# Gathering 32 instead of 16 tokens of the second group in a hybrid decoder step

## The chip, the cores and the metric

The kernel is one inference step of a one-layer hybrid decoder, in fp32, on one core of a Trainium2 chip. The metric is device microseconds of one execution. Before the change the median of three runs is 3455.68 us (3449.02 to 3456.92).

## What is computed

A step takes 512 new prompt tokens and 8 sample tokens (one new token for each of 8 sequences with a past) through one layer of width 2048:

```python
x = x + concat(diff_attention(h), ssd_scan(h)) @ w_out       # h = rmsnorm(x)
x = x + cross_attention(rmsnorm(x), memory) @ wo_x
x = x + peer(rmsnorm(x))

def peer(t):                          # 16384 experts; u_tab, v_tab: (16384, 2048)
    s = top16 of each half key, for each of 8 heads
    eid, g = top16 of the 256 sums, softmax of them          # 8 x 16 = 128 experts a token
    act = gelu(t . u_tab[eid])
    return sum over the 128 experts of g * act * v_tab[eid]
```

The output is the layer's result for both kinds of tokens, the new attention keys and values, the convolution and SSD states, and the memory keys and values. The change touches mostly how `peer` is done.

## The kernel before

**Two groups, one stream of stages.** The tokens go through the layer in two groups: group 0 holds 256 prompt tokens and the 8 samples (264 columns), group 1 the other 256 prompt tokens. For each group the stages follow one another: attention (qkv projections and heads, nine iterations), *prepare* (dt, B and C of the SSD part), *pairs* (the SSD heads), *out*, cross-attention (*mem*), *wo*, and the query projections and key selections of PEER (*peer*). Weight tiles of 1 MiB come through a ring of four, loaded by SyncE in one fixed order (the `for t in range(N_TILES)` loop). All orders are written out by hand: each engine has its own stream, and they meet by semaphores.

**PEER in two ways.** For the 256 prompt tokens of group 0 and the first XT = 16 of group 1, only the chosen experts are fetched. A *row* s is one indirect DMA by POOL (`rows_pool`, L2326) that gathers 128 expert rows of 2048 numbers, 1 MiB, into one of four row buffers; VectorE (`row_dve`) then multiplies and sums it against the tokens (up, L2276) or adds it, weighted, to the accumulator (down, L2288). POOL may gather row s once VectorE has used row s - 4. A block of 128 tokens needs 128 up rows and 128 down rows, XT tokens (spread over the 128 partitions, 128/XT copies) 2 XT rows: `ROWS = 4 * P + 2 * XT`, 544. Between blocks POOL stores and reloads the accumulator and the tokens. The other TD = 264 - XT = 248 columns, group 1's remaining tokens and the 8 samples, are computed densely over all 16384 experts: 128 up tiles (`up_pe`, L2340; 16 matmuls, 32 instructions, 1 MiB each), GELU on ACT (L2349), a multiplication by gates on VectorE (`gate_dve`, L2358), and 256 down tiles (`down_pe`, L2372; 8 matmuls, 16 instructions, 512 KiB each), which VectorE adds to the residual (`down_dve`, L2381; three banks).

**Where the rows stand.** VectorE's stream says after which piece of work how many rows come: `R_ATT` in each attention iteration of group 1, `R_SSD` in pairs, `R_OUT` in out, `R_CROSS`, `R_WO`, one in every second PEER head, then `R_SEL`, `R_GATE` and `R_LAST` in the gate stage. They sum to BEFORE = 211. The remaining rows are spread over the loop by `weight_of`:

```python
if st >= STEPS - 4:
    return 0.0
return 0.5 if st < EG or st >= STEPS - AHEAD else 1.0
```

**The gate stage** runs the first EARLY = 40 up tiles. Between them TensorE forms the dense gates, 4 columns at a time (*chunks*, NQ = TD/4 = 62; `gates_pe`, L2458, 8 instructions), from one-hot tiles made by VectorE (`highs_dve`, L2427; for the shared chunks both tiles) and ACT (`lows_act`, L2443 and L2446); ACT copies the result out (L2474), stores every fourth chunk, and the gates are loaded back by expert group (`gate_load`). The chosen experts of the gathered tokens of group 1 are sent across partitions by small DMAs after up tile 8 (`extra_choices`, 2 x 128/XT). A first pick (up tile 2) and a second pick (up tile 22), on VectorE, turn the selections of the two halves of group 1 into one-hot inputs (`FLAT`); the key selections of the second half run on VectorE in between.

**The loop** has 128 steps. Each has two down tiles; steps 8 to 95 also have an up tile, ahead by 32. In steps 2 to 9 VectorE makes the key selections of group 0's second block, and in step 10 its pick. SyncE loads up tiles into two buffers, down tiles into four. Its order around the start of the loop is: up tiles 2 to 38, down tiles 0 to 3, up tile 39, the gates of the first two expert groups:

```python
for j in range(2, EARLY):
    if j == EARLY - 1:
        for n in range(4):
            down_load(sp, n)
    up_load(sp, j)
    if j == EG:
        extra_choices(sp)
gate_load(sp, 0)
gate_load(sp, 1)
```

Before the loop the lines that the change touches are: `prepare_pe`, where dt's first product (semaphore s_dts) and second product (s_dt) lie around half a projection; `sample_keys_pe` (L801), which multiplies the samples by past keys that POOL fetched page by page; `wo_pe` (L1932); and SyncE's stores of the SSD and convolution states and loads of the memory keys, values and PEER keys during out.

Of the kernel before, what the change touches and what calls it, by code (L numbers as in the profile page):

```python
# [136 lines left out]
def decoder_step(nc, a):  # L137
    ctx = ExitStack()
    with ctx:
# [565 lines left out]
        s_dts = sem("s_dts")  # L705
# [203 lines left out]
        def prepare_pe(pe, gi):  # L909
# [6 lines left out]
            m.then_inc(s_dts, 1)  # L916
# [4 lines left out]
            if gi == 0:  # L921
                sample_new_pe(pe)
                sample_keys_pe(pe, 0)
# [54 lines left out]
        def prepare_act(act, gi):  # L978
# [12 lines left out]
            act.wait_ge(s_dts, gi + 1)  # L991
# [19 lines left out]
        def prepare_dve(dve, o, gi):  # L1011
# [12 lines left out]
            dve.wait_ge(s_dt, gi + 1)  # L1024
# [14 lines left out]
            for b in range(NB):  # L1039
# [3 lines left out]
                o.last(m) if b < NB - 1 else m.then_inc(s_dtn, 1)  # L1043
            been_read(dve, gi, "bc", 0, 3)
# [4 lines left out]
            for g in range(SG):  # L1049
# [3 lines left out]
                dve.tensor_copy(bnat[:, g, :, :].rearrange("p a b -> p (a b)"), ptr[:, 0:GT]).then_inc(s_bctc, 1)  # L1053
            if gi == 0:
                sample_new_dve(dve, o)

        def pairs_pe(pe, gi, i, proj, ssd):
# [44 lines left out]
            if gi == 0 and i == 0:  # L1102
                sample_keys_pe(pe, 1)
# [734 lines left out]
        def cross_b_pe(pe, c, proj, att):  # L1838
# [19 lines left out]
            quarter(2)  # L1858
            if att:
# [7 lines left out]
            quarter(3)  # L1867
            if att:
# [52 lines left out]

        def wo_pe(pe, gi):
# [3 lines left out]
            cols = COLS[gi]  # L1926
            for n in range(DC):
                tile = TILE[gi, "wo", n // 4, 0]
                open_use(pe, gi, "wo", n, 0, tile)
                for c in range(XH):  # L1930
                    k = (n % 4) * XH + c
                    m = pe.matmul(bank(cols, gi, "wo", n, 0), ring[:, tile % RING, k * P:(k + 1) * P], mix[:, c, 0:cols],  # L1932
                                  start=(c == 0), stop=(c == XH - 1))
                m.then_inc(s_tile, 1)
# [13 lines left out]
        XT = 16  # L1948
# [6 lines left out]
        AHEAD, GATED = EARLY - EG, 2 * EG  # L1955
# [55 lines left out]
        R_ATT, R_SSD, R_CROSS, R_WO = (1, 1, 1, 1, 2, 1), (1, 1, 2, 1), 4, 16  # L2011
        R_OUT = (2,) * DC
        R_SEL, R_GATE, R_LAST = 3, 1, 6
        OUT_END = AH * sum(R_ATT) + NP_ * sum(R_SSD) + sum(R_OUT)
        HEADS_END = OUT_END + XH * R_CROSS + R_WO + PH // 2
# [22 lines left out]
        def weight_of(st):  # L2038

            if st >= STEPS - 4:  # L2040
                return 0.0
            return 0.5 if st < EG or st >= STEPS - AHEAD else 1.0
# [11 lines left out]
        s_ul = [sem(f"s_ul{k}") for k in range(2)]  # L2054
# [275 lines left out]
        def up_pe(pe, j):  # L2330

            pe.wait_ge(s_ul[j % 2], 16 * (j // 2 + 1))
# [692 lines left out]
```

## Time and profile before

| | us |
|---|---|
| median of 3 runs | 3455.68 |
| profiled execution, its own time | 3453.45 |
| its span in the profile | 3451.8 |
| TensorE busy | 3218.6 |
| VectorE busy | 2204.7 |
| ACT busy | 559.7 |
| POOL busy | 771.6 |

The mean granted TensorE clock is 0.971 of full speed. In the trace the gate stage runs from 1578.8 us (first up tile) to 1955.5 us (first down tile), the loop from there to 3448.2 us. The profile names engines PE (TensorE's matmuls), PEld (its weight loads), DVE (VectorE), ACT (ScalarE), POOL (GpSimd) and SP (SyncE); L2340 is line 2340 of the kernel. A line of the chain of waits is one link of the work that ended last: either busy time of an engine, or the DMA or wait that released the next.

### The profile page before, as it was taken

How to read it: one execution, taken by the hardware profiler on the slowest of the kernel's cores; microseconds unless marked ns; L12 is line 12 of the kernel's file. 1: busy time of each engine (PE TensorE's matmuls, PEld its weight loads, DVE VectorE, ACT ScalarE, POOL GpSimd, SP SyncE). 2: the span in 40 equal slices, each digit the busy share in tenths (PEclk: the TensorE clock that was granted, in tenths of full speed). 3: DMA queues.
4: the chain of work that ended last, by engine and by line, in shares of the span. 5: the costliest groups of instructions: out<-in, count | busy, mean ns of one | idle time of the engine just before them, and what ended most of it. 6: DMA issues, size and time to landing. Idle time of an engine off the chain costs nothing.

```text
span 3451.8 us, 41019 instructions
## 1 busy us (share of the span) xinstructions
PE 3218.6 (93%) x15788; PEld 2784.4 (81%) x15788; DVE 2204.7 (64%) x3783; ACT 559.7 (16%) x1325; POOL 771.6 (22%) x688
## 2 busy tenths in 40 slices
PE   8998989999999887679989898999999999999999
PEld 6875778777787776557888787999999999999888
DVE  3234654177887976788876597566666566666664
ACT  2222210202332311113456100000000000000000
POOL 0102210001332333411321233222222222222331
PEclk9999999999999999899999999999999999999999
DMA  4539874437898989874889989999999999999996
GB/s 182 187 117 342 301 269 151 162 139 271 352 404 301 397 353 414 310 280 167 311 302 319 354 322 382 419 419 419 418 418 417 391 419 418 417 419 418 372 400 264
DMA packets 226003, 1131.91 MB, mean 328 GB/s; under 512 B 24850, under 2 KB 68082, under 8 KB 116866
## 3 DMA queue, kind: packets, MB, share of 16 engines
q0 software_dynamic: 93776, 631.45, 46.0%
q1 hardware_dynamic: 98962, 481.57, 35.9%
q10 hardware_dynamic: 33072, 16.27, 1.6%
q8 instruction: 126, 2.06, 0.2%
q14 instruction: 67, 0.55, 0.0%
HBM read 1093.54 MB, written 35.64 MB: 327 GB/s over the span
## 4 chain that ended last, share of the span: by engine, by line
PE 71%; DVE 13%; DMA 10%; issue 3%; ACT 2%; SPq 1%; POOL 0%; POOLq 0%; DVEq 0%; another core or an unknown queue 0%; ACTq 0%
PE pst L2340 22%; PE pj L2372 22%; PE pj L346 20%; DVE wide L2288 3%; DMA gs<-in_peer_u,arena 2%; DVE gs L2276 2%; DMA out_ssm_s<-arena 2%; DMA ring<-in_w 1%; DMA arena<-in_down 1%; DMA gates<-mix 1%; PE pj L1932 1%; DMA ring<-in_up 1%; PE pov L2458 1%; PE ptr L2458 1%; DVE arena L777 1%
## 5 line engine op out<-in xcount | busy, mean ns | idle before, releaser
L2340 PE MATMUL pst<-hb,ring 128*128 128x248 f32 x4096 | 888.4, 376 | 22.0 <-DMA ring<-in_up 18.1
L2340 PEld LDWEIGHTS pst<-hb,ring 128*128 128x128 f32 x4096 | 783.3, 192 | 103.4 <-DMA ring<-in_up 19.5
L2276 DVE CUSTOM_DVE_ANT_0 gs<-gs,wide 128x2048 f32<-128x2048 f32 x272 | 623.4, 2292 | 251.2 <-DMA gs<-in_peer_u,arena 246.5
L2288 DVE SCALAR_TENSOR_TENSOR wide<-gs,arena,wide 128x2048 f32<-128x2048 f32 x271 | 637.0, 2350 | 220.8 <-DMA gs<-in_peer_v,arena 213.8
L2326 POOL DMA_INDIRECT gs<-in_peer_v,arena x272 | 364.5, 1340 | 1017.7 <-DVE wide L2288 948.4
L2372 PE MATMUL pj<-arena 128*128 128x248 f32 x2560 | 558.6, 378 | 25.3 <-DVE xb L2381 17.4
L2372 PEld LDWEIGHTS pj<-arena 128*128 128x128 f32 x2560 | 493.9, 193 | 80.4 <-issue 18.9
L2326 POOL DMA_INDIRECT gs<-in_peer_u,arena x272 | 326.0, 1199 | 964.6 <-DVE arena L2276 785.1
L346 PE MATMUL pj<-hb,ring 128*128 128x256 f32 x2048 | 479.2, 388 | 3.8 <-DVE hb L278 1.6
L346 PEld LDWEIGHTS pj<-hb,ring 128*128 128x128 f32 x2048 | 391.4, 194 | 66.0 <-issue 10.1
L346 PE MATMUL pj<-gs,ring 128*128 128x264 f32 x1792 | 426.4, 391 | 3.0 <-DVE gs L278 2.0
L346 PEld LDWEIGHTS pj<-gs,ring 128*128 128x128 f32 x1792 | 337.1, 192 | 74.1 <-issue 18.5
L2372 PE MATMUL pj<-ring,arena 128*128 128x248 f32 x1536 | 328.9, 373 | 3.9 <-DMA arena<-in_down 3.3
L2372 PEld LDWEIGHTS pj<-ring,arena 128*128 128x128 f32 x1536 | 291.2, 190 | 36.2 <-DMA arena<-in_down 7.2
L346 PE MATMUL pj<-mix,ring 128*128 128x264 f32 (+1 forms) x1024 | 231.2, 389 | 15.7 <-DMA ring<-in_w 15.7
L346 PEld LDWEIGHTS pj<-mix,ring 128*128 128x128 f32 x1024 | 198.1, 194 | 48.1 <-DMA ring<-in_w 16.5
L2349 ACT ACTIVATE arena<-pst 128x248 f32<-128x248 f32 x80 | 30.2, 377 | 891.2 <-PE pst L2340 891.2
L2381 DVE TENSOR_TENSOR xb<-pj,xb 128x248 f32<-128x248 f32 x256 | 97.0, 410 | 103.4 <-PE pj L2372 103.4
L2427 DVE TENSOR_SCALAR arena<-con,arena 128x128 f32<-128x128 f32 x248 | 69.3, 351 | 55.9 <-PE pov L2458 31.6
L2349 ACT ACTIVATE ring<-pst 128x248 f32<-128x248 f32 x48 | 18.0, 377 | 492.3 <-PE pst L2340 469.1
L602 DVE SCALAR_TENSOR_TENSOR arena<-arena,par 128x264 f32<-128x264 f32 (+1 forms) x32 | 15.7, 489 | 106.2 <-ACT arena L542 105.6
L1932 PE MATMUL pj<-mix,ring 128*128 128x264 f32 (+1 forms) x256 | 60.2, 390 | 17.1 <-DVEq L307 16.1
(411 smaller groups left out, 2195.0 us busy)
## 6 DMA issues: line engine op xcount, KB each, us to landing
ring<-in_w SPq DMA_DIRECT2D x160, 1024.0 KB, 7.4
ring<-in_up SPq DMA_DIRECT2D x128, 1024.0 KB, 10.1
arena<-in_down SPq DMA_DIRECT2D x256, 512.0 KB, 11.1
mix<-gates SPq DMA_DIRECT2D x16, 992.0 KB, 15.2
gates<-mix ACTq DMA_DIRECT2D x15, 1024.0 KB, 8.3
xb<-in_cache_k POOLq DMA_DIRECT2D x16, 512.0 KB, 7.4
wide<-in_cache_k POOLq DMA_DIRECT2D x16, 512.0 KB, 7.6
xb<-in_cache_v POOLq DMA_DIRECT2D x16, 512.0 KB, 10.8
```

Source lines behind the costliest of these rows:

```text
L346: m = pe.matmul(bank(cols, gi, stage, i, j), ring[:, tile % RING, c * P:(c + 1) * P], src[:, c, 0:cols], start=(c == 0), stop=(c == DC - 1))
L777: o.step(dve.scalar_tensor_tensor(out=dst[:, 0:GT], in0=xraw[:, 3 - k:3 - k + GT], scalar=w(3 - k), in1=dst[:, 0:GT], op0=ALU.mult, op1=AL ...
L1932: m = pe.matmul(bank(cols, gi, "wo", n, 0), ring[:, tile % RING, k * P:(k + 1) * P], mix[:, c, 0:cols], start=(c == 0), stop=(c == XH - 1))
L2276: dve.tensor_tensor_reduce(out=row(s), in0=row(s), in1=hnat[:, :], scale=1.0, scalar=0.0, op0=ALU.mult, op1=ALU.add, accum_out=adot[:, n:n ...
L2288: dve.scalar_tensor_tensor(out=acc[:, :], in0=row(s), scalar=wexp[:, n:n + 1], in1=acc[:, :], op0=ALU.mult, op1=ALU.add).then_inc(s_used, 1)
L2326: pool.indirect_dma_start(out=row(s), out_offset=None, in_=a["peer_u"] if up else a["peer_v"], in_offset=bass.IndirectOffsetOnAxis(ap=whic ...
L2340: m = pe.matmul(pst[:, j % 2, 0:TD], ring[:, j % 2, c * P:(c + 1) * P], hb[:, c, XT:TA], start=(c == 0), stop=(c == DC - 1))
L2349: act.activation(slot(j // EG)[:, j % EG, :], pst[:, j % 2, 0:TD], ACT.Gelu).then_inc(s_gl, 1)
L2372: m = pe.matmul(sums(n), value_tile(n)[:, k * P:(k + 1) * P], slot(r)[:, k, :], start=(k == 0), stop=(k == EG - 1))
L2381: dve.tensor_tensor(xb[:, c, XT:TA], sums(n), xb[:, c, XT:TA], ALU.add).then_inc(s_ev, 1)
L2427: dve.tensor_scalar(highs[q % 3][:, i * P:(i + 1) * P], co("iota"), flat[:, 0, t:t + 1], flat[:, 2, t:t + 1], ALU.is_equal, ALU.mult).then ...
L2458: m = pe.matmul((ptr, pov)[q % 2][:, i * P:(i + 1) * P], lows[q % 3][:, i * P:(i + 1) * P], highs[q % 3][:, i * P:(i + 1) * P], start=True ...
```

## The change

XT becomes 32: 32 tokens of group 1 are gathered and 232 columns are dense. ROWS is 576, NQ 58, the first half has 24 chunks instead of 28, and 15 stored batches of gates become 14 and a rest as before; `extra_choices` issues 8 small DMAs instead of 16. BEFORE is 222: the first attention iteration of group 1 has 4 rows instead of 7, prepare 5 instead of none, out 30 instead of 32 (none after its last chunk), 3 stand ahead of cross-attention and 3 behind the FFN norm, wo has 13 instead of 16, and each of the 8 selections in the gate stage is followed by 4 instead of 3. In the loop the first ten steps weigh 0.25 (before: the first eight 0.5). The second pick moves from up tile 22 to 25. The up tiles of the gate stage are loaded in two halves, and down tiles 2 and 3 are loaded after the first group's gates. In prepare, dt's two products count on one semaphore, and for group 0 the products of the samples' new keys and of the first past page stand ahead of the B/C projection, those of the second page at prepare's end. The first three output tiles of wo do three of their four chunks during the last cross-attention iteration. SyncE's loads of memory keys, memory values and PEER keys are spread over out tiles 6, 10 and 13, and the stores of the two states move to peer tiles 1 and 4.

```diff
@@ prepare_pe, prepare_act: one semaphore for both products of dt
-            m.then_inc(s_dts, 1)
+            m.then_inc(s_dt, 1)
+            if gi == 0:
+                sample_new_pe(pe)
+                sample_keys_pe(pe, 0)
             project(pe, gi, "bc", 0, 3, H[gi], 0, DC // 2, cols)
...
             project(pe, gi, "bc", 0, 3, H[gi], DC // 2, DC, cols)
             if gi == 0:
-                sample_new_pe(pe)
-                sample_keys_pe(pe, 0)
+                sample_keys_pe(pe, 1)
...
-            act.wait_ge(s_dts, gi + 1)
+            act.wait_ge(s_dt, 2 * gi + 1)
@@ prepare_dve
-        def prepare_dve(dve, o, gi):
+        def prepare_dve(dve, o, gi, rows=(0,) * 5):
...
                 convolve(o, dve, gi, NP_ + j, bc[:, j, :])
-            dve.wait_ge(s_dt, gi + 1)
+                rows_dve(dve, o, rows[j])
+            dve.wait_ge(s_dt, 2 * gi + 2)
...
+            rows_dve(dve, o, rows[3])
             been_read(dve, gi, "bc", 0, 3)
...
+            rows_dve(dve, o, rows[4])
             if gi == 0:
                 sample_new_dve(dve, o)
@@ pairs_pe
-            if gi == 0 and i == 0:
-                sample_keys_pe(pe, 1)
@@ cross_b_pe
             quarter(2)
+            if not proj:
+                wo_part_pe(pe, 1, 0, 0, XH - 1)
+                wo_part_pe(pe, 1, 1, 0, XH - 1)
...
             quarter(3)
+            if not proj:
+                wo_part_pe(pe, 1, 2, 0, XH - 1)
@@ wo_part_pe (new), wo_pe
+        def wo_part_pe(pe, gi, n, c0, c1):
+            cols, tile = COLS[gi], TILE[gi, "wo", n // 4, 0]
+            if c0 == 0:
+                open_use(pe, gi, "wo", n, 0, tile)
+                pe.wait_ge(s_xoc, XH * gi + c1)
+            for c in range(c0, c1):
+                k = (n % 4) * XH + c
+                m = pe.matmul(bank(cols, gi, "wo", n, 0), ring[:, tile % RING, k * P:(k + 1) * P], mix[:, c, 0:cols],
+                              start=(c == 0), stop=(c == XH - 1))
+            if c1 == XH:
+                m.then_inc(s_tile, 1)
...
             for n in range(DC):
...
+                wo_part_pe(pe, gi, n, XH - 1 if gi and n < SB else 0, XH)
@@ constants and row counts
-        XT = 16
+        XT = 32
...
-        AHEAD, GATED = EARLY - EG, 2 * EG
+        AHEAD, GATED, LATE = EARLY - EG, 2 * EG, 2
...
-        R_ATT, R_SSD, R_CROSS, R_WO = (1, 1, 1, 1, 2, 1), (1, 1, 2, 1), 4, 16
-        R_OUT = (2,) * DC
-        R_SEL, R_GATE, R_LAST = 3, 1, 6
-        OUT_END = AH * sum(R_ATT) + NP_ * sum(R_SSD) + sum(R_OUT)
-        HEADS_END = OUT_END + XH * R_CROSS + R_WO + PH // 2
+        R_ATT, R_FIRST, R_PREP, R_SSD = (1, 1, 1, 1, 2, 1), (1, 1, 1, 1, 0, 0), (1, 1, 1, 1, 1), (1, 1, 2, 1)
+        R_NORM, R_CROSS, R_WO = 3, 4, 13
+        R_OUT = (2,) * 15 + (0,)
+        R_SEL, R_GATE, R_LAST = 4, 1, 6
+        OUT_END = sum(R_FIRST) + (AH - 1) * sum(R_ATT) + sum(R_PREP) + NP_ * sum(R_SSD) + sum(R_OUT)
+        HEADS_END = OUT_END + R_NORM + XH * R_CROSS + R_WO + R_NORM + PH // 2
...
-            return 0.5 if st < EG or st >= STEPS - AHEAD else 1.0
+            if st < LATE + PH:
+                return 0.25
+            return 0.5 if st >= STEPS - AHEAD else 1.0
@@ up_pe, up_load: the first 40 up tiles come in two halves
-            pe.wait_ge(s_ul[j % 2], 16 * (j // 2 + 1))
+            pe.wait_ge(s_ul[j % 2][0], 16 * (j // 2 + 1))
...
             for c in range(DC):
+                if c == DC // 2 and j < EARLY:
+                    m.then_inc(s_uh, 1)
+                    pe.wait_ge(s_ul[j % 2][1], 16 * (j // 2 + 1))
...
-            if j < 2:
-                sp.wait_ge(s_tile, LAST[N_TILES - RING + j])
-            else:
+            if j >= EARLY:
                 sp.wait_ge(s_u, j - 1)
-            sp.dma_start(ring[:, j % 2, :], a["up"][j]).then_inc(s_ul[j % 2], 16)
+                sp.dma_start(ring[:, j % 2, :], a["up"][j]).then_inc(s_ul[j % 2][0], 16)
+                return
+            for k in range(2):
+                if j < 2:
+                    sp.wait_ge(s_tile, LAST[N_TILES - RING + j])
+                else:
+                    sp.wait_ge(*((s_uh, UH + j - 1), (s_u, j - 1))[k])
+                n = slice(k * (D // 2), (k + 1) * (D // 2))
+                sp.dma_start(ring[:, j % 2, n], a["up"][j][:, n]).then_inc(s_ul[j % 2][k], 16)
@@ experts_sp
                 if j == EARLY - 1:
-                    for n in range(4):
-                        down_load(sp, n)
+                    down_load(sp, 0)
+                    down_load(sp, 1)
                 up_load(sp, j)
...
             gate_load(sp, 0)
+            down_load(sp, 2)
+            down_load(sp, 3)
             gate_load(sp, 1)
@@ place of the second pick, spread of the gate chunks
-        FLAT = {2: 0, 22: 1}
-        LAST_GATES = EARLY - 4
+        FLAT_B, LAST_GATES = 25, EARLY - 4
+        FLAT = {2: 0, FLAT_B: 1}
...
-                if k < 22:
-                    return NQ_HALF * min(max(k - 3, 0), 18) // 18
-                return NQ_HALF + (NQ - NQ_HALF) * min(k - 22, LAST_GATES - 22) // (LAST_GATES - 22)
+                if k < FLAT_B:
+                    return NQ_HALF * min(max(k - 3, 0), FLAT_B - 4) // (FLAT_B - 4)
+                return NQ_HALF + (NQ - NQ_HALF) * min(k - FLAT_B, LAST_GATES - FLAT_B) // (LAST_GATES - FLAT_B)
@@ SyncE's stream
-                if t == TILE[1, "out", 5, 0]:
-                    sp.wait_ge(s_ymix, 2 * NP_)
-                    sp.dma_start(a["ssm_p"].rearrange("s p t -> p s t"), hsave[:, :, :]).then_inc(s_hout, 16)
-                    sp.dma_start(a["conv_p"], tail[:, :, :]).then_inc(s_hout, 16)
-                if t == TILE[1, "out", 8, 0]:
+                if t == TILE[1, "out", 6, 0]:
...
+                if t == TILE[1, "out", 10, 0]:
                     sp.dma_start(vall[:, :, :], mv_d.rearrange("c p t -> p c t")).then_inc(s_mem_b, 16)
+                if t == TILE[1, "out", 13, 0]:
                     sp.dma_start(pks[:, :, :], a["keys"]).then_inc(s_keys, 16)
+                if t == TILE[1, "peer", 1, 0]:
...
+                if t == TILE[1, "peer", 4, 0]:
+                    sp.dma_start(a["conv_p"], tail[:, :, :]).then_inc(s_hout, 16)
@@ VectorE's stream, group 1
-                    attention_dve(dve, o, gi, g, g < AH, g > 0, *((R_ATT,) if gi and g else ()))
+                    attention_dve(dve, o, gi, g, g < AH, g > 0, *(((R_FIRST if g == 1 else R_ATT),) if gi and g else ()))
...
-                prepare_dve(dve, o, gi)
+                prepare_dve(dve, o, gi, *((R_PREP,) if gi else ()))
...
+                if gi:
+                    rows_dve(dve, o, R_NORM)
                 o.renew()
...
+                if gi:
+                    rows_dve(dve, o, R_NORM)
                 heads_dve(dve, o, gi)
```

## Rows read from the trace of the kernel before

**Rows 1.** The page: span; GB/s moved in each of 40 equal slices.
```profile
span 3451.8 us, 41019 instructions
...
GB/s 182 187 117 342 301 269 151 162 139 271 352 404 301 397 353 414 310 280 167 311 302 319 354 322 382 419 419 419 418 418 417 391 419 418 417 419 418 372 400 264
```
**Rows 2.** Windows: length; PE, PEld, DVE, ACT, POOL busy; clock; DMA share; GB/s.
```profile
1580.00:1900.00 320.00, 299.13 (x1597) 272.82 (x1597) 243.88 (x580) 165.91 (x360) 64.80 (x40) 0.97 0.80 287
1955.00:2091.00 136.00, 118.14 (x544) 105.52 (x544) 127.06 (x319) 4.76 (x8) 43.63 (x22) 0.94 0.85 324
2091.00:2700.00 609.00, 608.90 (x2899) 552.94 (x2900) 382.11 (x415) 16.98 (x45) 145.09 (x149) 1.00 1.01 418
2730.00:2740.00 10.00, 10.00 (x50) 9.09 (x49) 4.59 (x5) 0.38 (x1) 5.79 (x6) 1.00 1.04 235
3210.00:3414.00 204.00, 194.53 (x903) 171.97 (x902) 131.17 (x146) 0.22 (x1) 73.58 (x43) 0.98 0.97 383
```
**Rows 3.** The chain of waits in the loop: start us, us, what.
```profile
2091.10 9.39 PE pj L2372 x32
...
2301.29 6.69 PE pst L2340 x32
2307.98 6.69 PE pj L2372 x32
...
3204.89 20.29 PE pj L2372 x97
...
3431.78 16.39 PE pj L2372 x64
```
**Rows 4.** Waits of 2900 to 3000 us: total us, times, longest.
```profile
DVE wide L2288 <- DMA gs<-in_peer_v,arena: 38.7, 25, 3.2
```
**Rows 5.** DMA issues of 2200 to 2700 us: count, median us to landing.
```profile
gs<-in_peer_u,arena POOLq DMA_INDIRECT x118, 14.1
```
**Rows 6.** The chain in group 0, at 264 columns.
```profile
470.18 89.00 PE pj L346 x400
```
**Rows 7.** The chain in the gate stage.
```profile
1648.77 8.05 DMA ring<-in_up
...
1666.63 0.89 PE pov L2458 x8
...
1691.21 10.87 DMA ring<-in_up
```
**Rows 8.** The page: groups; busy us, mean ns of one; idle before, releaser.
```profile
L2288 DVE SCALAR_TENSOR_TENSOR wide<-gs,arena,wide 128x2048 f32<-128x2048 f32 x271 | 637.0, 2350 | 220.8 <-DMA gs<-in_peer_v,arena 213.8
...
L2427 DVE TENSOR_SCALAR arena<-con,arena 128x128 f32<-128x128 f32 x248 | 69.3, 351 | 55.9 <-PE pov L2458 31.6
```
**Rows 9.** Waits of TensorE, 3205 to 3450 us.
```profile
PE pj L2372 <- DMA arena<-in_down: 8.9, 8, 5.1
```
**Rows 10.** The chain before the first down pair.
```profile
1918.28 29.73 DMA gates<-mix
...
1948.08 4.54 DMA mix<-gates
```
**Rows 11.** Waits of TensorE, 1578 to 1956 us.
```profile
PE pov L2387 <- DVEq L2236: 7.3, 1, 7.3
```
**Rows 12.** The chain at group 1's first attention iteration.
```profile
849.21 2.29 DVE gs L2276
```
**Rows 13.** VectorE's timeline at the end of out.
```profile
1371.53 0.42 DVE L306 TENSOR_TENSOR xb<-pj,xb 128x256 f32<-128x256 f32 x1
...
1378.99 0.42 DVE L332 TENSOR_TENSOR arena<-arena 128x256 f32<-128x256 f32 x1
```
**Rows 14.** Waits of TensorE, 1385 to 1512 us.
```profile
PE pj L1932 <- DVEq L307: 16.1, 12, 2.1
```
**Rows 15.** Waits of TensorE, 235 to 300 us.
```profile
PE pj L801 <- DMA xb<-in_cache_k: 3.1, 1, 3.1
```
**Rows 16.** Slices of 3.5 us of the out stage, 1240 to 1380 us: GB/s.
```profile
GB/s 5 0 37 375 424 424 422 425 417 396 419 435 426 419 413 408 413 405 408 420 417 426 414 419 424 424 396 421 391 337 426 419 435 414 424 426 421 414 428 424
```

## The prediction before the run

> **What bounds the kernel now.** I read the page's slices first: from the 25th on the DMA engines move 417 to 419 GB/s in nearly every one [rows 1]. The table by stages comes second, since a mean over the span cannot choose between two busy parties: from 2091 to 2700 us TensorE is busy for 608.9 of 609 us, and the DMA share is 1.01 at 418 GB/s [rows 2]. Third the chain of waits: there it is nothing but up tile, down pair, up tile, down pair, each 32 instructions in 6.69 us [rows 3]. TensorE sets the pace, and the full step lasts 13.39 us.
>
> The waits say how near the second limit is. In 100 us of this stretch VectorE waits 25 times, 38.7 us in all, for a gathered row of the down table [rows 4], and a gather takes 14.1 us to land [rows 5]. A full step asks for 3.14 rows, one up tile, two half-size down tiles and 0.11 MiB of gates: 5.26 MiB, 412 GB/s over 13.39 us. (BEFORE is 211, so 333 rows lie in the loop, over step weights that sum to 106.) The 418 moved are 1.5% above that demand, and the waits show the surplus going into catching up.
>
> **What a column costs.** At 248 columns 32 instructions take 6.69 us, 209 ns each; at 264 columns 400 take 89.00 us, 222.5 ns [rows 3, 6]. That is 0.84 ns a column, so 196 ns at 232 columns: 6.27 us for 32, 12.53 us for a full step. Weights set no floor above it: the 8 instructions of a gate chunk, at 128 columns, take 0.89 us, 111 ns each [rows 7]. Over 8192 instructions TensorE saves 8192 x 13.4 ns = 110 us. Against it stand 32 rows more, 32 MiB or 80 us of transfer at 418 GB/s, and 32 x 2.45 us = 78 us of VectorE (a row is 2.35 us [rows 8], and I count 0.1 for the gap). The question is in which stage each falls.
>
> **The loop, full steps.** BEFORE becomes 222, so 354 rows stay in the loop; the weights now sum to 102.5, since the first ten steps count 0.25. A full step has 3.454 rows and asks for 5.567 MiB, 5.84 MB. At 418 GB/s that is 13.95 us, above TensorE's 12.53 and above the old 13.39. So the pace passes to the transfers: from the start of step 12 (2091) to step 95 (3205) [rows 3], 83 steps, 83 x 0.56 = **+47 us**. Between 2730 and 2740 the gathers change block (POOL reloads the accumulator) and the rate falls to 235 GB/s [rows 2]; today TensorE's pace hides it, afterwards (418 - 235) GB/s x 10 us = 1.8 MB are missing: **+4**.
>
> The Trainium skill, "DMA: Bandwidth & Descriptors", gives in its section "Measured" 425 GB/s for a core that streams alone, and says under "Where 436 GB/s comes from" that for transfers from HBM about 358 GB/s binds. The trace moves 418 for 600 us, so the second does not bind here; by the first a full step would be 13.74 us, an estimate, the +47 would be +29, and the time 3432.
>
> **The loop, first steps.** Today the stretch from 1955 to 2091 belongs to VectorE, busy 127 of 136 us; TensorE is busy 118 [rows 2]. Eight key selections and a pick stand there among 25 rows. With weights of 0.25 some 15.5 rows stand in the first twelve steps: 9.6 x 2.45 = 23.5 us of VectorE less, 112 left. TensorE's own work there is 8 x 6.27 + 4 x 12.53 = 100. I take 117 for what was 136, **-19** (bounds -24 and -10).
>
> **The loop, tail.** From step 95's down pair (3205) to the end of the last (3448) [rows 3] it is 243 us today. TensorE's work in it is 33 pairs, 221 us, and the rest are waits such as those for down tiles, 8.9 us [rows 9]. Afterwards a half-weight step asks for 2.73 MiB, 6.84 us at 418 GB/s, against 6.27 of TensorE: 28 x 6.84 + 5 x 6.27 = 223 us. At today's mean of 383 GB/s there [rows 2] it is 241. I stay by that row, 240: **-3** (bounds -20 and +4). Loop in all: **+29**.
>
> **Gate stage.** The chain before the first down pair is the last gate store, 29.73 us, its load, 4.54 [rows 10], and the multiply; all of it shifts with the last gate chunk, which follows up tile 36. Up to there 37 tiles save 0.42 us each, -16, and four chunks of 0.89 us fall away, -4. Waits for up tiles of 8.05 and 10.87 us lie on the chain [rows 7]; half loads start half a tile earlier, and 8 small choice loads instead of 16 stand ahead of the first of them: half of both, -9. TensorE's wait for the second pick, 7.3 us [rows 11], goes: its place moves three tiles later, and VectorE (8 rows more, 16 instructions of 0.35 us fewer [rows 8]) comes some 14 us later. Two down tiles fewer beside the store are 1 MiB, -2.5. That is -39. Against it stand 8 MiB more beside the up loads, 20 us of transfer in a stretch with a share of 0.80 [rows 2], and 34 chunks in 11 tiles where there were 14: VectorE then needs 2.6 us a chunk (four of 0.35 and half a row), 8.1 us a tile before the shared ones, TensorE 9.0, so either is soon late. I give 20 back: **-19** (bounds -32 and -6).
>
> **Before the gate stage** rows are moved on or off the chain.
> - First attention iteration of group 1: three rows stand on the chain from 849.21 on [rows 12]. They go: -7.
> - Prepare of group 1: five rows, 12.3 us, in a stretch where VectorE's short convolutions and TensorE release one another. I take +7 (bounds 0, if all hide, and +12).
> - Out: two rows stand between the last added chunk, 1371.53, and the last square, 1378.99 [rows 13]: -7. A half-MiB store leaves a stage whose transfers run at their limit: -1. The memory and key loads are spread, but no byte goes: 0. Three rows come back ahead of cross-attention, beside ACT and TensorE work that VectorE has to wait for: +2.5 (bounds 0 and +7).
> - wo: TensorE waits 12 times for VectorE's adds, 16.1 us [rows 14]; three rows fewer, and the first three tiles' matmuls mostly done early: -7. The three rows behind the FFN norm lie beside the first projection: 0, or +7 without that cover.
> - Group 0: the sample keys are asked for earlier, so TensorE's wait of 3.1 us for a page goes [rows 15]: -3 (bounds -5 and +2, as dt's second product stands behind them). With one semaphore for both products nothing waits longer: 0.
> Together **-16** (bounds -30 and +2).
>
> **Sum.** 29 - 19 - 16 = -6 on the profiled execution's own 3453.45 us (span 3451.8 and 1.65 around it), which is 2.2 us under the median 3455.68. On the median: **3450 us**.
>
> **Rivals.**
> *A, the transfers can do more (clearly faster).* The flat 418 is then demand, not ceiling. For it: single slices of 3.5 us in the out stage reach 424 to 435 GB/s [rows 16]. Against it: VectorE waits for rows all along, at a share of 1.01. At 430 GB/s a full step is 13.58 us, +16 in place of +47: 3419. Without any limit TensorE's 12.53 would give -71 there and 3330, which those waits exclude.
> *B, the two paces don't mesh (slower).* Once transfers set the pace, TensorE stalls for a tile at one moment and for an eviction behind a late row at the next; while it stalls, the dense buffers are full, only gathers run, and the rate falls under 418. It decides from the point at which a full step asks for more than 13.39 us of transfer. For it: the tail, where the demand (2.57 MiB in 6.69 us, 403 GB/s) is below the ceiling, yet 383 is moved and TensorE waits. Against it: four row buffers are always asking. At 410 GB/s a step is 14.24 us, +71: 3474; at 400 it is 14.6, +100: 3503.
> *C, the narrower matmul isn't shorter.* The loop, bound by transfers, would hardly notice; the gate stage would lose its 16: 3466. The two widths measured speak against it.
>
> **How the numbers follow.** Forecast 0.45, own range 3436 to 3467; A 0.25, 3405 to 3436; B 0.22, 3467 to 3505; C 0.08. Faster by over 0.3% (10 us, about what can be told from no change) means under 3445: all of A and a third of the forecast, 0.41. Slower means over 3466: B, half of C and the forecast's edge, 0.30. The rest is 0.29. The range 3415 to 3490 leaves out the far ends of A and B.
>
> **What would show it.** A full step of 13.9 to 14.0 us, TensorE busy about 90% of it and waiting for tiles and evictions, the share still 1.01 at 418; up tiles of 6.27 us where nothing is waited for; the first down pair 30 to 40 us before 1955, step 12 some 20 us nearer to it. Wrong: a full step of 13.5 us or less (A), under 412 GB/s in mid loop (B), a first down pair no earlier than 1935.

## The result and the profile after

The changed kernel takes 3466.89 us (median of 6 runs, 3461.51 to 3476.98), the kernel before 3453.24 us (median of 6). The ratio is 1.0045, with a 95% interval from 1.0025 to 1.0065: slower, by about 14 us. The forecast was 3450, with 3415 to 3490 as its range: the time lies in the range, and the change went the other way.

The profiled execution took 3468.27 us, its span is 3466.6. From its page: the span, the slices, and the chain's shares by engine and by line.

```profile
span 3466.6 us, 41055 instructions
...
GB/s 185 191 132 322 306 269 150 160 128 259 371 405 335 400 346 408 348 257 240 401 328 335 300 339 419 419 419 419 419 413 397 413 419 418 416 419 419 415 399 288
...
DMA 41%; PE 34%; DVE 16%; issue 4%; POOL 2%; ACT 2%; POOLq 0%; SPq 0%; DVEq 0%; another core or an unknown queue 0%; ACTq 0%
DMA gs<-in_peer_u,arena 19%; PE pj L346 18%; DMA gs<-in_peer_v,arena 15%; PE pst L2359 5%; DVE gs L2292 4%; PE pj L2391 4%; DVE wide L2304 4%; DMA arena<-in_down 3%; POOL gs L2342 2%; PE pj L1936 1%; DMA gates<-mix 1%; DMA out_ssm_s<-arena 1%; DMA xb<-in_cache_k 1%; PE pov L2477 1%; DVE arena L776 1%
```

Before, the transfers reached 417 to 419 GB/s from the 25th slice on [rows 1]; they still do, and no more. What is new is the owner of the chain: DMA holds 41% of it and TensorE 34%, and two of its three largest lines are the gathers, gs<-in_peer_u and gs<-in_peer_v, with 19% and 15%. TensorE's pace, which was the whole chain of the loop [rows 3], has gone from it.

The windows of the changed kernel, in the order of those in [rows 2]: most of the gate stage, the first twelve steps, full steps, the tail. The columns are length, busy us of PE, PEld, DVE, ACT and POOL, granted clock, DMA share and GB/s.

```profile
1570.00:1890.00 320.00, 295.06 (x1666) 284.73 (x1665) 270.35 (x584) 166.24 (x356) 88.55 (x52) 0.98 0.89 329
1924.90:2040.60 115.70, 111.13 (x545) 106.24 (x545) 102.95 (x306) 4.69 (x8) 19.54 (x12) 0.96 0.76 288
2040.60:2600.00 559.40, 521.37 (x2546) 498.21 (x2547) 353.23 (x378) 14.16 (x39) 141.52 (x141) 0.96 1.01 417
3213.00:3435.00 222.00, 200.46 (x960) 184.32 (x959) 153.98 (x171) 0.59 (x2) 71.35 (x51) 0.97 0.98 399
```

In full steps TensorE is busy 521 of 559 us where it was busy throughout, and the rate is 417 GB/s. The chain there (start, us, what) is a row, the wait for the next gather, a row:

```profile
2406.47 14.43 DMA gs<-in_peer_u,arena
...
2420.93 2.29 DVE gs L2292
...
2423.49 14.67 DMA gs<-in_peer_u,arena
```

And the waits from step 12 to step 95 (us in all, times, longest):

```profile
DVE gs L2292 <- DMA gs<-in_peer_u,arena: 214.8, 137, 5.8
DVE wide L2304 <- DMA gs<-in_peer_v,arena: 213.5, 140, 9.4
...
PE pj L2391 <- DVE xb L2400: 73.8, 25, 8.6
```

TensorE waits 25 times, 73.8 us in all, for an eviction (L2400; VectorE adds a pair's sums to the residual), which stands in VectorE's queue behind a row that has not landed. For its own tiles (ring<-in_up, arena<-in_down) that view has no wait of TensorE at all.

Cut at the same instructions in both traces (first up tile, first down pair, starts of the pairs of step 12 and step 95, end of the last pair), the two executions differ so:

| stretch | before, us | after, us | difference | predicted |
|---|---|---|---|---|
| to the first up tile | 1578.8 | 1568.7 | -10.1 | -16 |
| gate stage | 376.7 | 356.1 | -20.6 | -19 |
| first twelve steps | 135.6 | 115.7 | -19.9 | -19 |
| step 12 to 95, 83 full steps | 1113.6 | 1175.9 | +62.3 | +51 |
| step 95 to the last pair | 243.4 | 246.5 | +3.1 | -3 |
| all, with 3.6 at the end | 3451.8 | 3466.6 | +14.8 | -6 |

A full step lasts 14.17 us instead of 13.42 on the average of these 83. So every stage but the tail moved the way the working said; three of the five sizes were off, all three to the same side. The changed kernel's times in the four lower stretches repeat within 2 us in the other traces that have the same code there; that of the first stretch varies by 9 us (1563.8 to 1572.5).

### The profile page after: what moved, and what is told of

Its sections match the earlier page's. It is cut to its first block, busy times and chain, and to the rows that moved or that the text cites. A ratio compares the mean times of both kernels' runs of the same rounds, so it can differ in the third digit from the quotient of the medians.

```text
span 3466.6 us, 41055 instructions
## 1 busy us (share of the span) xinstructions
PE 3155.6 (91%) x15756; PEld 2811.2 (81%) x15756; DVE 2267.7 (65%) x3815; ACT 547.8 (16%) x1301; POOL 796.4 (23%) x716
## 4 chain that ended last, share of the span: by engine, by line
DMA 41%; PE 34%; DVE 16%; issue 4%; POOL 2%; ACT 2%; POOLq 0%; SPq 0%; DVEq 0%; another core or an unknown queue 0%; ACTq 0%
DMA gs<-in_peer_u,arena 19%; PE pj L346 18%; DMA gs<-in_peer_v,arena 15%; PE pst L2359 5%; DVE gs L2292 4%; PE pj L2391 4%; DVE wide L2304 4%; DMA arena<-in_down 3%; POOL gs L2342 2%; PE pj L1936 1%; DMA gates<-mix 1%; DMA out_ssm_s<-arena 1%; DMA xb<-in_cache_k 1%; PE pov L2477 1%; DVE arena L776 1%
## 5 line engine op out<-in xcount | busy, mean ns | idle before, releaser
L2292 DVE CUSTOM_DVE_ANT_0 gs<-gs,wide 128x2048 f32<-128x2048 f32 x288 | 660.0, 2292 | 281.1 <-DMA gs<-in_peer_u,arena 277.2
L2359 PE MATMUL pst<-hb,ring 128*128 128x232 f32 x4096 | 829.3, 361 | 8.2 <-DMA ring<-in_up 4.4
L2304 DVE SCALAR_TENSOR_TENSOR wide<-gs,arena,wide 128x2048 f32<-128x2048 f32 x287 | 674.4, 2350 | 235.5 <-DMA gs<-in_peer_v,arena 228.3
L2391 PE MATMUL pj<-arena 128*128 128x232 f32 x2560 | 550.1, 377 | 87.5 <-DVE xb L2400 52.4
L2342 POOL DMA_INDIRECT gs<-in_peer_v,arena x288 | 390.7, 1357 | 1009.1 <-DVE wide L2304 946.7
L2391 PEld LDWEIGHTS pj<-arena 128*128 128x128 f32 x2560 | 510.5, 201 | 121.1 <-issue 60.0
L346 PEld LDWEIGHTS pj<-hb,ring 128*128 128x128 f32 x2048 | 393.0, 195 | 74.5 <-issue 10.1
L2391 PE MATMUL pj<-ring,arena 128*128 128x232 f32 x1536 | 327.2, 374 | 38.7 <-DVE xb L2400 26.5
L346 PEld LDWEIGHTS pj<-mix,ring 128*128 128x128 f32 x1024 | 196.1, 192 | 42.1 <-issue 12.1
L2368 ACT ACTIVATE arena<-pst 128x232 f32<-128x232 f32 x80 | 29.0, 363 | 910.2 <-PE pst L2359 910.2
L2400 DVE TENSOR_TENSOR xb<-pj,xb 128x232 f32<-128x232 f32 x256 | 92.3, 393 | 81.9 <-PE pj L2391 81.7
L2368 ACT ACTIVATE ring<-pst 128x232 f32<-128x232 f32 x48 | 17.4, 363 | 503.9 <-PE pst L2359 503.9
## 6 DMA issues: line engine op xcount, KB each, us to landing
arena<-in_down SPq DMA_DIRECT2D x256, 512.0 KB, 10.6
```

The lines of the kernel that those rows point to most:

```text
L346: m = pe.matmul(bank(cols, gi, stage, i, j), ring[:, tile % RING, c * P:(c + 1) * P], src[:, c, 0:cols], start=(c == 0), stop=(c == DC - 1))
L2292: dve.tensor_tensor_reduce(out=row(s), in0=row(s), in1=hnat[:, :], scale=1.0, scalar=0.0, op0=ALU.mult, op1=ALU.add, accum_out=adot[:, n:n ...
L2304: dve.scalar_tensor_tensor(out=acc[:, :], in0=row(s), scalar=wexp[:, n:n + 1], in1=acc[:, :], op0=ALU.mult, op1=ALU.add).then_inc(s_used, 1)
L2342: pool.indirect_dma_start(out=row(s), out_offset=None, in_=a["peer_u"] if up else a["peer_v"], in_offset=bass.IndirectOffsetOnAxis(ap=whic ...
L2359: m = pe.matmul(pst[:, j % 2, 0:TD], ring[:, j % 2, c * P:(c + 1) * P], hb[:, c, XT:TA], start=(c == 0), stop=(c == DC - 1))
L2368: act.activation(slot(j // EG)[:, j % EG, :], pst[:, j % 2, 0:TD], ACT.Gelu).then_inc(s_gl, 1)
```

## Experiments

The theory after the result: from step 12 to 95 the time is the bytes that are moved, divided by a rate of 416 GB/s that does not change, wherever that is more than TensorE's own time. The 16 tokens cost there what their rows weigh, and the other edits gain ahead of it. The first rival: the tokens do no harm, the other edits do. The second: not bytes but the round trip of a row through the four buffers, or VectorE, sets the pace.

**Sixteen tokens, everything else kept.**

```diff
-        XT = 32
+        XT = 16
```

> The changed kernel with XT back at 16: 248 dense columns, 544 rows, 8 copies of the choices, every other edit kept. Theory (transfers pace the changed loop at 418 GB/s; the tokens cost, the other edits gain): a full step is 13.39 us again, so the 62 us that steps 12 to 95 lost come back; the stages before keep their -10, the gate stage keeps about -5 of its -21 (TensorE's narrower columns go), the first steps keep about -15. 3453 - 30 = 3423 us (3410 to 3435). Rival (the other edits are worth nothing and hurt, the tokens do no harm): 3453 or more.

3422.67 us (6 runs, 3420.23 to 3429.43); against the kernel before 0.9926, interval 0.991 to 0.9942. The total was met to a microsecond, and in part by luck: the gate stage gains nothing on the kernel before (379.5 us against 376.7, where -5 was expected), while the stages before it gain 14.1 us (-10 expected) and the first twelve steps 18.1 (-15). The full steps return to 1111.7 us for 83, 13.39 each, and TensorE is busy in all of them (window of step 12 to 95 of this kernel):

```profile
2062.00:3173.00 1111.00, 1110.72 (x5310) 1008.49 (x5309) 688.97 (x650) 31.47 (x84) 254.38 (x272) 1.00 1.01 416
```

The first rival falls. The other edits are worth some 28 us (3451.03 of the kernel before, beside it, to 3422.67), the 16 tokens cost some 44: 64 in the full steps, less 23 in the gate stage, and a few in the other stretches. This version beats both kernels. The working for it is simple: 222 rows ahead of the loop and weights that sum to 102.5 leave 322 / 102.5 = 3.14 rows for a full step, which is what it had before, so the eleven rows moved ahead of the loop are paid back in the first ten steps and nothing is pushed into the full ones.

**Narrow columns without the rows.**

```diff
-        XT = 32
+        XT, XR = 32, 16
...
-        ROWS = 4 * P + 2 * XT
+        ROWS = 4 * P + 2 * XR
...
```

This kernel leaves out half of the third block's rows; the lines of VectorE, ACT and POOL that count those rows follow XR.

> The changed kernel, with 232 dense columns, but only 16 of the 32 rows of the third block's up part and of its down part gathered (half of the experts of the extra tokens are left out). Theory (transfers pace full steps): bytes are those of before, 463 MB between step 12 and 95, so a full step falls from 14.17 us only to 13.3 (1106 us for 83 steps, against TensorE's 12.53 each); 3467 - 70 - 5 in the tail = 3392 us (3380 to 3405). Rival A of the prediction (the transfers can do more than 418): 12.53 us a step, 1040 us, total about 3325.

3395.25 us (4 runs), 83 full steps in 1106.8 us, 13.33 each. The window:

```profile
2041.00:3147.00 1106.00, 1064.65 (x5310) 1023.86 (x5309) 684.57 (x649) 30.31 (x84) 250.59 (x267) 0.98 1.01 416
```

TensorE's own 83 steps are 1040 us at this width; the profile has it busy 1065 of 1106, at a granted clock of 0.98. So 71 us less of TensorE's work in the full steps bring 7 us, and those are the 2.9 MB that this kernel moves less (459.9 against 462.8, 7 us at 416 GB/s). Rival A of the prediction falls: with TensorE idle for 4% of the time the transfers move no more than they did.

**Bytes taken away, arithmetic kept.**

```diff
-            sp.dma_start(value_tile(n), a["down"][n]).then_inc(s_vl[n % 4], 16)
+            w = EG * P if n < 4 else EG * P // 2
+            sp.dma_start(value_tile(n)[:, 0:w], a["down"][n][:, 0:w]).then_inc(s_vl[n % 4], 16)
```

> The changed kernel, with only the first half of each down tile loaded from the fifth on (the second half of the weights is stale). 1 MiB a step fewer, same rows, same instructions. Theory (bytes at 418 GB/s pace the loop): 4.57 MiB a step are 11.5 us, under TensorE's 12.53, so TensorE paces: 83 x 12.53 = 1040 us instead of 1176, tail 25 us shorter, total about 3305 us (3290 to 3325). Rival (each row's round trip through four buffers, landing 13.7 us and 2.4 us of VectorE, paces the loop, whatever else is loaded): a full step stays near 14.1 us, total near 3465.

3344.07 us (4 runs), a full step 12.95 us. Neither number was met, and the first because the expectation was worked out wrongly: two down tiles of 512 KiB cut by half are 0.5 MiB a step, not 1. The bytes of the stretch say so:

```profile
DMA packets 79192, 445.24 MB, mean 414 GB/s; under 512 B 8832, under 2 KB 8832, under 8 KB 31360
```

445 MB in 1075 us are 414 GB/s: still the transfers' pace. To get below it the up tiles of the loop were halved too (columns 0 to 1023 of 2048), which makes the 1 MiB:

```diff
-                sp.dma_start(ring[:, j % 2, :], a["up"][j]).then_inc(s_ul[j % 2][0], 16)
+                sp.dma_start(ring[:, j % 2, 0:D // 2], a["up"][j][:, 0:D // 2]).then_inc(s_ul[j % 2][0], 16)
```

> The changed kernel, with half of each down tile from the fifth on and half of each up tile in the loop loaded: 1 MiB a step fewer than in the changed kernel, which is what the run with half down tiles was meant to be (two half tiles of 256 KiB are 0.5 MiB, and it moved 444 MB at 414 GB/s). Theory (bytes pace the loop until TensorE does): 4.57 MiB a step are 11.5 us, so TensorE's 12.53 paces: 1040 to 1050 us from step 12 to 95, total 3312 us (3300 to 3325). Rival (below 12.95 us a step the round trip of the rows or VectorE paces): 3344.

3304.8 us (4 runs, 3301.44 to 3311.12), 83 full steps in 1040.3 us, 12.53 each: TensorE's time at 232 columns as it was worked out from two widths [rows 3, 6]. The window, and the waits in it:

```profile
2040.00:3079.00 1039.00, 1039.00 (x5307) 1008.06 (x5306) 758.73 (x699) 30.08 (x83) 453.54 (x299) 1.00 0.98 392
```

```profile
DVE xb L2400 <- PE pj L2391: 136.3, 71, 2.7
DVE gs L2292 <- DMA gs<-in_peer_u,arena: 76.2, 75, 4.2
```

How long a gather takes to land (count, median us), in the changed kernel and in this one:

```profile
gs<-in_peer_u,arena POOLq DMA_INDIRECT x142, 13.7
...
gs<-in_peer_u,arena POOLq DMA_INDIRECT x146, 10.2
```

With as many rows as in the changed kernel VectorE now waits for TensorE, and a row's landing, 13.7 us there, shrinks to 10.2 when other bytes go: the round trip follows from the bytes and is no limit at this pace. The second rival falls. What halving removed is bytes alone; instructions and rows are the same.

**The block change.** The accumulator's store and reload and the reload of the gathered tokens, cut to 128 of 2048 columns:

```diff
-                    pool.dma_start(a["y_p"][0], acc[:, :]).then_inc(s_y0, 16)
+                    pool.dma_start(a["y_p"][0][:, 0:P], acc[:, 0:P]).then_inc(s_y0, 16)
...
-                    pool.dma_start(acc[:, :], far[1]).then_inc(s_near, 16)
+                    pool.dma_start(acc[:, 0:P], far[1][:, 0:P]).then_inc(s_near, 16)
...
-                        pool.dma_start(hnat[g * XT:(g + 1) * XT, :], far[3, 0:XT]).then_inc(s_near, 16)
+                        pool.dma_start(hnat[g * XT:(g + 1) * XT, 0:P], far[3, 0:XT, 0:P]).then_inc(s_near, 16)
```

> The changed kernel, with the moves of a block change cut to 128 of 2048 columns (accumulator stored and reloaded, tokens reloaded; so the outputs of the gathered tokens are left wrong in part). 3 MiB fewer between step 12 and 95, and one more MiB in the tail. Theory (the prediction left these bytes and the dip around them too small): 3.1 MB at 418 GB/s are 7.5 us, and the dip of some 4 us goes in part, one more MiB is 2.5 us in the tail: -8 to -14, about 3456 us. Rival (they lie beside other work and cost nothing): 3467.

3453.59 us (10 runs), 1.0002 of the kernel before (0.999 to 1.0014): 13 us less than the changed kernel. The stretch is 1163.5 us, 12.4 shorter, with

```profile
DMA packets 78842, 485.44 MB, mean 417 GB/s; under 512 B 8824, under 2 KB 8888, under 8 KB 31430
```

485.4 MB in place of 488.7. 3.3 MB at 416 GB/s are 7.8 us, and the other 4.6 are about the dip: from 2660 to 2670 us, in the reload, the changed kernel moves 268 GB/s and this one 410. The prediction had the dip and not the bytes.

**The old step weights.**

```diff
-            if st < LATE + PH:
-                return 0.25
-            return 0.5 if st >= STEPS - AHEAD else 1.0
+            return 0.5 if st < EG or st >= STEPS - AHEAD else 1.0
```

> The changed kernel with the step weights of before (0.5 in the first eight steps instead of 0.25 in the first ten). Theory (transfers pace the full steps, VectorE the first ones; what one gives the other takes): 26.7 instead of 15.5 rows in the first twelve steps, 27 us more of VectorE, stretch 116 to some 138 us; full steps have 3.34 rows, so 9.9 MB fewer to step 95, 1176 to some 1150 us. Net about -4: 3463 us (3455 to 3471). Rival (the first steps' gain is clear profit, as the prediction's sum has it): +19, 3486.

3455.05 us (10 runs; 1.0012 of the kernel before, 1.0001 to 1.0023), 12 us less than the changed kernel and at the lower edge of what was expected. First twelve steps 135.5 us (+19.8), step 12 to 95 1153.6 (-22.3), tail 239.9 (-6.6). So what the light first steps give, the full steps and the tail take back, and 9 us more. The window of its full steps:

```profile
2057.00:3210.00 1153.00, 1074.84 (x5310) 1027.66 (x5311) 725.63 (x681) 30.00 (x83) 280.20 (x287) 0.97 1.01 415
```

**Rows before out as they were.**

```diff
-        R_ATT, R_FIRST, R_PREP, R_SSD = (1, 1, 1, 1, 2, 1), (1, 1, 1, 1, 0, 0), (1, 1, 1, 1, 1), (1, 1, 2, 1)
+        R_ATT, R_FIRST, R_PREP, R_SSD = (1, 1, 1, 1, 2, 1), (1, 1, 1, 1, 2, 1), (0, 0, 0, 0, 0), (1, 1, 2, 1)
...
-        R_OUT = (2,) * 15 + (0,)
+        R_OUT = (2,) * DC
```

> The changed kernel with rows before out's end as they were: 7 in the first attention iteration, none in prepare, 2 behind every out chunk; still 222 before the loop. By the trace of the changed kernel: first iteration +5, prepare -5.5, out +4: 3470 us (3466 to 3475). By the prediction's terms (-7, +7, -7): 3474. Rival (these moves are noise): 3467.

3471.88 us (5 runs, 3466.13 to 3473.8), 1.0053 of the kernel before with an interval from 1.0037 to 1.007, which overlaps that of the changed kernel. In the trace the first up tile starts at 1574.7 us, 6.0 later than in the changed kernel, but 5.5 of these lie ahead of group 1's first projection, where the two kernels have the same code. From that projection to the first up tile it is 767.0 us against 766.5, and the changed kernel and the nine variants with the same rows there range from 761.0 to 769.5. So neither the time nor the trace tells the sum of these moves from noise, and the rival stands. The single moves do stand out of that spread: attention 251.0 us (244.1 to 245.7 in the ten), prepare and pairs 178.2 (184.9 to 190.1), from out to the first cross-attention product 145.2 (141.4 to 142.9). They cancel in the main.

**The up tiles of the gate stage whole.** Up_pe's second wait goes, and up_load is again

```diff
-            for k in range(2):
...
+            sp.dma_start(ring[:, j % 2, :], a["up"][j]).then_inc(s_ul[j % 2][0], 16)
```

> The changed kernel with the up tiles of the gate stage loaded whole again. Theory (half loads take TensorE's waits for up tiles away): gate stage +3 to +8 us, 3472. Rival (the gate stage ends with the gates' chunks, which VectorE and ACT pace, so nothing): 3467.

3483.33 us (4 runs, 3473.53 to 3486.69). The gate stage takes 376.1 us, 20.0 more where 3 to 8 were expected, and as much as in the kernel before. TensorE's waits for up tiles in it:

```profile
PE pst L2356 <- DMA ring<-in_up: 19.7, 9, 4.9
```

The same edit on the version with 16 tokens:

> The version with 16 tokens and every other edit, but the up tiles of the gate stage loaded whole. Theory (a load of 1 MiB must land within one tile's time; at 248 columns a tile leaves 0.42 us more): half loads are worth less than the 20 us they are worth at 232 columns: +10 us (+5 to +16), 3433. Rival (at 248 columns they are worth nothing, as the gate stage there is as long as in the kernel before): 3423.

3436.02 us (4 runs, 3431.0 to 3439.46), gate stage 390.1 us against 379.5: 10.6 more. The four versions of the gate stage, all with the other edits:

| up tiles | 248 columns, us | 232 columns, us |
|---|---|---|
| whole | 390.1 | 376.1 |
| in two halves | 379.5 | 356.1 |

So half loads are worth 20 us at 232 columns and 11 at 248, and the narrower columns (with their four chunks and eight choice loads fewer) 14 us with whole tiles and 23 with halves. Together they bring 34.0 us, 9.4 more than each by itself. And the kernel before, also with whole tiles at 248 columns, took 376.7: the other edits of this stage cost it 13.4 us. VectorE has eight rows more there (8 x 2.35 us, busy 286.9 us in place of 268.6); which of those edits costs the time no run shows.

**The gates earlier, with 16 tokens.** In the version with 16 tokens TensorE's waits in the gate stage are

```profile
PE pj L2391 <- DVE arena L2381: 10.9, 1, 10.9
PE ptr L2477 <- ACT mix L2493: 9.3, 6, 1.6
PE pst L2359 <- DMA ring<-in_up: 8.0, 2, 5.3
```

The first is the wait for the gates before the first down pair. To shorten it:

```diff
-        FLAT_B, LAST_GATES = 25, EARLY - 4
+        FLAT_B, LAST_GATES = 25, EARLY - 6
```

> The version with 16 tokens and every other edit, with the last gate chunk after up tile 34 instead of 36. In that version TensorE stands 10.9 us before the first down pair, waiting for the last gate store and its load. Theory (the chain from the last chunk through store and load ends the gate stage): the store starts earlier by up to two tiles, less what VectorE and ACT lose with 34 chunks in 9 tiles: -4 us (-9 to 0), 3419. Rival (chunks are paced by VectorE and ACT, which have the same work): 3423.

3433.95 us (4 runs, 3426.93 to 3435.12), 11 us more. The gate stage takes 390.5 us. Its waits:

```profile
PE ptr L2477 <- ACT mix L2493: 12.8, 7, 2.2
PE pst L2359 <- DMA ring<-in_up: 12.1, 3, 6.6
```

The theory is refuted on both of its links. Counted from the first up tile, the last chunk ends 5 us later though two up tiles fewer stand ahead of it, since TensorE waits longer among the chunks (12.8 in place of 9.3 us for ACT's copies, 12.1 in place of 8.0 for up tiles). And the last store, which now runs beside two more up tiles, takes 34.09 us where it took 28.34:

```profile
1916.70 34.09 DMA gates<-mix
```

## Why the prediction was wrong, step by step

**What bounds the kernel: right in kind.** That the transfers take over, that some 418 GB/s is a ceiling for this mix and that TensorE's saving is lost in the full steps is shown by the runs from two sides. Bytes and time of step 12 to 95, from the traces:

| kernel | MB moved | us | GB/s | TensorE busy |
|---|---|---|---|---|
| before | 462.8 | 1113.6 | 416 | 100% |
| 16 tokens, other edits kept | 461.9 | 1111.7 | 416 | 100% |
| 32 tokens, rows left out | 459.9 | 1106.8 | 416 | 96% |
| old step weights | 478.7 | 1153.6 | 415 | 93% |
| small block change | 485.4 | 1163.5 | 417 | 93% |
| changed kernel | 488.7 | 1175.9 | 416 | 92% |
| half down tiles | 445.2 | 1075.2 | 414 | 98% |
| half down and half up tiles | 407.6 | 1040.3 | 392 | 100% |

From 445 to 489 MB the time follows the bytes at 414 to 417 GB/s, whichever kind of byte is added or taken away. In the first two rows TensorE and the transfers are at their limits together; in the last TensorE alone sets the pace. By the 425 GB/s of the Trainium skill, "DMA: Bandwidth & Descriptors", section "Measured", the changed kernel's 489 MB would take 1150 us, an estimate; the trace has 1176, and the measurement decides.

**The step that failed: the loop, full steps (+51, measured +62.3).** The working set the schedule's demand, 5.26 MiB a step, against 418 GB/s moved, and called the 1.5% between them a surplus that serves for catching up. It was no surplus. The same view of the kernel before, from step 12 to 95, gives

```profile
DMA packets 75578, 462.81 MB, mean 416 GB/s; under 512 B 8483, under 2 KB 8483, under 8 KB 30977
```

462.8 MB; 83 steps of 5.26 MiB are 457.8. The other 5 MB are moved every time: 3 MiB at the block change, 0.8 MB of instruction fetches (the two instruction queues), three rows that stood behind at step 12 (264 gathers instead of 261), less two up tiles that had been loaded by then. The changed kernel moves

```profile
DMA packets 79160, 488.70 MB, mean 416 GB/s; under 512 B 8827, under 2 KB 8827, under 8 KB 31315
```

488.7 MB, the old bytes plus 83 x 0.31 MiB = 27 MB, less 1. Worked out from the trace's bytes the term was (462.8 + 27) / 416 = 1177 us, +64; worked out from the schedule it was 51. The run with the small block change shows the 7.8 us of these bytes by themselves. That is 11 of the 21 us by which the sum was off; the tail and the stages ahead of the gate stage have 6 each, and the gate stage and the first steps came out 2.5 better.

**The tail (-3, measured +3.1).** In the kernel before, an eviction starts 3.5 us after its matmuls at step 95; in the changed kernel 14.6 us, since there the rows never catch up in the full steps. The tail has to work this off while its own half-weight steps already ask for the full rate; TensorE's waits for down tiles went from 8.9 [rows 9] to

```profile
PE pj L2391 <- DMA arena<-in_down: 17.1, 20, 5.1
```

Its rate rose from 383 to 399 GB/s [rows 2], so the rate that the working took for it was too low, and yet the tail is not shorter than it said. What grew are the bytes: 50 rows are gathered after step 95 in place of 43, and the tail moves 90.8 MB in place of 84.1. That the backlog is the cause is argued from the traces and not shown. The old weights, which leave less to full steps, shorten the tail by 6.6 us (eviction 9.7 us after its matmuls, 48 rows), which agrees; but the kernel with rows left out enters the tail just as late, 14.3 us, and its tail takes 243.3 us, with 45 rows. So the rows still to come fit better than the lateness, and the cause stays open.

**Before the gate stage (-16, measured -10.1).** By instructions that both kernels have: attention of group 1 -5.5 (said -7), prepare and pairs +6.1 (+7), from out to the first cross-attention product -4.7 (-8 and +2.5), from there to the first up tile -5.8 (-7), group 0 -0.1 (-3). That is one trace of each. From group 1's first projection on, the kernel before takes 776.6 us, the changed kernel 766.5, and the nine variants with the same rows 761.0 to 769.5. So this stretch gains 7 to 16 us where 13 were said, and the 6 us that it lacks in the table are no more than the spread between traces. The -3 of group 0 is not there. At out's end the last square now follows the last added chunk at once, where 7 us lay between [rows 13]:

```profile
1372.13 0.42 DVE L306 TENSOR_TENSOR xb<-pj,xb 128x256 f32<-128x256 f32 x1
1372.70 0.89 DVE L332 TENSOR_TENSOR arena<-arena 128x256 f32<-128x256 f32 x2
```

But cross-attention's first product starts only 4.2 us earlier, 1377.4 in place of 1381.6: the chunk is added 0.6 us later, and the time from the end of the last square to that product is 3.8 us in place of 2.2. In group 0 the wait for the page went from 3.1 us [rows 15] to none, and one of 2.0 us for VectorE took its place.

**Gate stage (-19, measured -20.6): right in sum, not in all its parts.** The last store and its load still end the stage and are as long as before, within 0.9 us [rows 10]:

```profile
1888.66 28.90 DMA gates<-mix
...
1917.58 4.49 DMA mix<-gates
```

TensorE's waits for up tiles, in the kernel before and in the changed one:

```profile
PE pst L2340 <- DMA ring<-in_up: 18.1, 4, 13.1
...
PE pst L2359 <- DMA ring<-in_up: 4.4, 1, 4.4
```

The 13.1 us stood before the last up tile, which was loaded behind four down tiles. With whole tiles and two down tiles ahead of it no wait is longer than 4.9 us, so that part comes from the new order. The working gave the narrower columns and their chunks -20 and the half loads a part of -9, and for all else it had +10 (20 given back, less 7.3 for the second pick and 2.5 for the store). The runs show -34.0 for the first two and +13.4 for the rest, against the kernel before. The wait for the second pick did not go: it is 5.9 us in place of 7.3 [rows 11]. And the columns and the half loads are not two separate gains, as each is worth 9.4 us more with the other. That a tile's load should land within one tile's time would explain it (the 40 whole tiles land in 7.4 us in the median at 232 columns, and one takes TensorE 6.27), but this is argued: at 248 columns it is 7.5 us against 6.69, not much nearer.

**First steps (-19, measured -19.9): right, and no gain.** VectorE has less to do there, 103.0 us in place of 127.1 [rows 2], and TensorE is now busy 111 of 116 us. But the rows went into full steps that are paced by bytes. The sum had both sides, the 19 here and 3.45 instead of 3.34 rows there, and did not put them against each other. The run with the old weights does: +19.8 and -28.9.

Rival B had the right sign with another mechanism: its rate under 412 is not there. Rival C fell with the half tiles' 12.53 us a step.

## What to carry to other kernels

Where two resources are nearly balanced, work moved from one to the other is worth only what the second has left, and that is to be read from the bytes that the trace shows moved in the stretch, not from what the schedule asks for: the bytes left out of a count are small against the total and not against the margin. An edit that frees a resource in one stretch and loads another is priced in both at once. And a change made of many edits is best split by resource before it is judged: here one edit cost about 44 us and the rest gained 28.

## What was not expected of the hardware

The DMA share did not tell the ceiling from a pace set by TensorE: it is 0.98 at 392 GB/s and 1.01 at 416. What told them apart is who waits: at 392 VectorE's evictions wait for TensorE, in the changed kernel, at 416, TensorE waits for them. And the rate over the stretch was nearly the same, 414 to 417 GB/s, whether gathers of 1 MiB made up three fifths of the bytes (277 of 463 MB in the kernel before) or over two thirds (301 of 445 MB with half down tiles), beside dense tiles of 256 KiB to 1 MiB.
